# RWKV inverse products on all four array quarters, weight halves in another place, low-rank products as row tiles

**Profile.** One profiled execution on the slowest core, in us unless ns is written; L12 is line 12 of the kernel. 1 busy time (PEld: TensorE's weight loads), 2 busy tenths in 40 slices (PEclk: granted clock), 3 DMA queues, 4 the chain that ended last, 5 costly groups with the idle time before them and its releaser, 6 DMA issues.

```text
span 1265.1 us, 26440 instructions
## 1 busy us (share of the span) xinstructions
PE 1235.9 (98%) x9988; PEld 1108.2 (88%) x9988; DVE 892.9 (71%) x1737; ACT 668.7 (53%) x1281; POOL 240.7 (19%) x358
## 2 busy tenths in 40 slices
PE   7999999999999999999999999999999999999997
PEld 6999999899989988999889977888888977888886
DVE  6778888756766767878746667777746866877744
ACT  5565555544367646666435467434435677443432
POOL 0112222231345202333303000121200100122100
PEclk9999999999999999999999999999999999999999
DMA  8321211115421354554555422545454633445552
GB/s 344 130 101 69 69 68 69 69 68 183 167 86 68 117 186 164 169 194 169 199 195 196 163 100 101 187 179 199 172 196 172 210 122 129 167 177 187 192 187 86
DMA packets 27058, 189.95 MB, mean 150 GB/s; under 512 B 2992, under 2 KB 3248, under 8 KB 4816
## 3 DMA queue, kind: packets, MB, share of 16 engines
q1 hardware_dynamic: 25920, 182.61, 40.2%
q0 software_dynamic: 1040, 5.96, 1.5%
HBM read 186.47 MB, written 1.05 MB: 148 GB/s over the span
## 4 chain that ended last, share of the span: by engine, by line
PE 91%; DVE 3%; ACT 3%; issue 1%; DVEq 1%; DMA 1%; POOLq 0%; POOL 0%; ACTq 0%; SPq 0%
PE ps L620 35%; PE ps L566 16%; PE ps L681 12%; PE ps L683 6%; PE ps L932 3%; PE ps L591 1%; PE ps L764 1%; PE ps L600 1%; PE ps L772 1%; PE ps L1033 1%; PE ps L949 1%; PE ps L1023 1%; PE ps L832 1%; ACT h_both L1521 1%; PE ps L1043 1%
## 5 line engine op out<-in xcount | busy, mean ns | idle before, releaser
L1543 ACT ACTIVATE w_hi<-ring 128x1024 fp32r<-128x1024 f32 x125 | 132.6, 1060 | 292.0 <-PE ps L620 152.8
L2116 DVE TENSOR_TENSOR w_lo<-ring,w_hi 128x1024 fp32r<-128x1024 f32 x125 | 155.4, 1243 | 129.4 <-ACT w_hi L1543 129.2
L681 PE MATMUL ps<-h_both,w_hi 128*128 128x512 f32 x672 | 237.7, 399 | 0.0
L683 PE MATMUL ps<-h_both,w_lo 128*128 128x256 f32 x672 | 188.7, 281 | 0.0
L620 PE MATMUL ps<-h_both,w_hi 128*128 128x256 f32 x912 | 165.7, 284 | 0.8 <-DVE w_lo L2122 0.8
L2122 DVE TENSOR_TENSOR w_lo<-ring,w_hi 128x1024 fp32r<-128x1024 f32 x125 | 157.8, 1262 | 0.0
L681 PEld LDWEIGHTS ps<-h_both,w_hi 128*128 128x128 f32 x672 | 126.3, 188 | 31.4
L566 PE MATMUL ps<-oT_r,ring_r 128*128 128x256 f32 x512 | 144.2, 282 | 0.0
L620 PEld LDWEIGHTS ps<-h_both,w_hi 128*128 128x128 f32 x912 | 142.5, 192 | 1.4 <-DVE w_lo L2122 1.2
L1548 ACT ACTIVATE w_hi<-ring 128x1024 fp32r<-128x1024 f32 x125 | 130.8, 1046 | 0.0
L620 PE MATMUL ps<-h_both,w_lo 128*128 128x256 f32 x456 | 129.0, 283 | 0.0
(11 more groups left out here) (441 smaller groups left out, 2869.9 us busy)
## 6 DMA issues: line engine op xcount, KB each, us to landing
ring<-in_weights SPq DMA_DIRECT2D x170, 1024.0 KB, 4.8
arena<-in_aux POOLq DMA_DIRECT2D x1, 2112.0 KB, 13.3
grow<-in_rows POOLq DMA_DIRECT2D x3, 512.0 KB, 4.8
cst<-in_consts SPq DMA_DIRECT2D x1, 1497.5 KB, 18.2
x<-in_x SPq DMA_DIRECT2D x2, 512.0 KB, 4.5
arena<-in_swbias POOLq DMA_DIRECT2D x1, 1024.0 KB, 10.5
arena<-arena POOLq DMA_DIRECT2D x1, 1024.0 KB, 12.7
out<-xn SPq DMA_DIRECT2D x4, 256.0 KB, 2.2
```

The source lines that it names most:

```text
L681: pe.matmul(bank[:].rearrange("p (a t) -> p a t", a=2), hi, h_both[:, :, k, :], start=k == 0, stop=False)
L683: m = pe.matmul(bank[:, 0:S], lo, h_hi[:, k, :], start=False, stop=k == KT - 1)
L1543: act.activation(w_hi[:, half_of(u0, m), WH:], ring[:, (u0 + m) % RING, WH:], ACT.Copy).then_inc(w_hi_p, 1)
L2116: dve.tensor_tensor(w_lo[:, half_of(u0, m), WH:], ring[:, (u0 + m) % RING, WH:], w_hi[:, half_of(u0, m), WH:].bitcast(F32), ALU.subtract). ...
```

**Starting point.**

| what | value |
|---|---|
| median of 3 runs | 1266.38 us (1266.21 to 1267.42) |
| profiled execution | 1266.9 us, span 1265.1 us |
| TensorE, VectorE, ScalarE, GpSimd busy | 98%, 71%, 53%, 19% of the span |
| window 120 to 160 us (RWKV phases): TensorE, VectorE, ScalarE, GpSimd | 39.88, 32.73, 22.64, 13.57 us of 40 |
| window 200 to 240 us, the same four | 38.47, 33.35, 21.97, 13.62 us of 40 |
| granted clock of TensorE | 0.999 over the span |

**Reference program.**

```python
def wkv7_scan(r, w, k, v, a, b):
    def step(state, inp):
        r_t, w_t, k_t, v_t, a_t, b_t = inp
        sa = jnp.einsum('bhvk,bhk->bhv', state, a_t)
        state = (state * w_t[:, :, None, :] + sa[..., None] * b_t[:, :, None, :]
                 + v_t[..., None] * k_t[:, :, None, :])
        return state, jnp.einsum('bhvk,bhk->bhv', state, r_t)
    ...

def rwkv7_time_mix(z, mu, w0, w2, a0, a2, g2, k_k, k_a, r_k, ln_w, ln_b):
    ...
    z = z + (prev - z) * mu
    r, k, v, wd, ad, gd = split_cols(z, RWKV_SPLIT)
    w_log = -jax.nn.softplus(-(w0 + jnp.tanh(wd) @ w2)) - 0.5
    decay = jnp.exp(-jnp.exp(w_log.astype(f32)))
    a = jax.nn.sigmoid(a0 + ad @ a2)          # wd, ad: 64 columns each
    ...
    y = wkv7_scan(r_h, heads(decay), k_h, v_h, -kk, kk * a_h)
    ...
```

**Modification.** Levels 1 to 3: each level has eight P products, eight Q products and eight Z products. Before, P (own columns) and Q (crossed) alternate on all four quarters, and the Z products follow on two of them. After, half of the P products write crossed columns, to the bank of Q, so that two rounds of P and four rounds of Z beside Q each fill four quarters. ScalarE then copies a shorter straight part and a longer crossed part. Line 874: the two low-rank products with 64 useful rows use 64 rows each, into two banks. ScalarE's first half of unit 2n+8 moves behind the third u, VectorE's first half behind the third state and its second half behind the fourth r.

```diff
--- before.py
+++ after.py
@@ -871,8 +871,9 @@
             def low_rank(m):
 
                 after(pe, pq0_ready, m)
-                pe.matmul(ps[2][:, 0:S], aux[:, m, 0:128], lora[:, 0, :], start=True, stop=True)
-                pe.matmul(ps[2][:, S:2 * S], aux[:, m, 128:256], lora[:, 0, :], start=True, stop=True).then_inc(lr_mm, 1)
+                pe.matmul(ps[2][:, 0:S], aux[0:HD, m, 0:128], lora[0:HD, 0, :], start=True, stop=True).then_inc(lr_mm, 1)
+                pe.matmul(ps[6][:, S:2 * S], aux[HD:P, m, 128:256], lora[HD:P, 0, :],
+                          start=True, stop=True).then_inc(lr_mm, 1)
 
             def center(n):
 
@@ -978,18 +979,30 @@
                 def square_p(own, c):
                     return quarter(own(ps[4])[:, cols[c]], own(q_)[:, c, :], own(p_)[:, c, :])
 
+                def crossed_p(own, other, c):
+                    return quarter(other(ps[5])[:, cols[c - 2]], own(q_)[:, c, :], own(p_)[:, c, :])
+
                 def square_q(own, other, c):
-                    return quarter(other(ps[5])[:, cols[c]], own(p_)[:, c, :], own(q_)[:, c, :])
+                    return quarter(other(ps[5])[:, 2 * CH + c * CH:3 * CH + c * CH], own(p_)[:, c, :], own(q_)[:, c, :])
 
                 def times_z(own, c, bank=6):
                     return quarter(own(ps[bank])[:, cols[c]], own(q_)[:, c, :], own(z_)[:, c, :])
 
-                if lvl < 4:
+                if lvl == 0:
                     for c in range(NC):
                         for own, other in halves:
                             p_last = square_p(own, c)
                             q_last = square_q(own, other, c)
                     p_last.then_inc(pow_p, 1)
+                    q_last.then_inc(pow_q, 1)
+                elif lvl < 4:
+                    for i in range(6):
+                        for own, other in halves:
+                            last = square_p(own, i) if i < 2 else times_z(own, i - 2)
+                            q_last = crossed_p(own, other, i + 2) if i < 2 else square_q(own, other, i - 2)
+                        if i == 1:
+                            last.then_inc(pow_p, 1)
+                    last.then_inc(z_mm, 1)
                     q_last.then_inc(pow_q, 1)
                 elif lvl == 4:
                     for c in range(NC):
@@ -997,11 +1010,6 @@
                             q_last = square_q(own, other, c)
                             z_last = times_z(own, c)
                     q_last.then_inc(pow_q, 1)
-                    z_last.then_inc(z_mm, 1)
-                if lvl in (1, 2, 3):
-                    for c in range(NC):
-                        for own, other in halves:
-                            z_last = times_z(own, c)
                     z_last.then_inc(z_mm, 1)
                 if lvl == 5:
                     for c in range(NC):
@@ -1672,9 +1680,9 @@
 
             def low_rank(m):
 
-                act.wait_ge(lr_mm, m + 1)
+                act.wait_ge(lr_mm, 2 * m + 2)
                 act.activation(th_w, ps[2][:, 0:S], ACT.Tanh, scale=0.5, bias=half[:, m, 0:1])
-                act.activation(th_a, ps[2][:, S:2 * S], ACT.Tanh, scale=0.5, bias=half[:, m, 1:2]).then_inc(lora_out, 1)
+                act.activation(th_a, ps[6][:, S:2 * S], ACT.Tanh, scale=0.5, bias=half[:, m, 1:2]).then_inc(lora_out, 1)
 
             def decays(m):
 
@@ -1702,12 +1710,15 @@
             def take_powers(m, lvl):
 
                 if lvl < 4:
+                    straight = S if lvl == 0 else 2 * CH
                     act.wait_ge(pow_p, 4 * m + lvl + 1)
-                    act.activation(PQ[lvl % 2][:, 0].rearrange("p c t -> p (c t)"), ps[4][:, 0:S],
+                    act.activation(PQ[lvl % 2].rearrange("p w c t -> p (w c t)")[:, 0:straight], ps[4][:, 0:straight],
                                    ACT.Copy).then_inc(pq_ready, 1)
                 act.wait_ge(pow_q, 5 * m + lvl + 1)
+                crossed = slice(2 * CH if 0 < lvl < 4 else S, 2 * S)
                 for own, other in ((slice(0, HD), slice(HD, P)), (slice(HD, P), slice(0, HD))):
-                    ins = act.activation(PQ[lvl % 2][own, 1].rearrange("p c t -> p (c t)"), ps[5][other, 0:S], ACT.Copy)
+                    ins = act.activation(PQ[lvl % 2][own].rearrange("p w c t -> p (w c t)")[:, crossed],
+                                         ps[5][other, crossed.start - 2 * CH:2 * S - 2 * CH], ACT.Copy)
                 ins.then_inc(pq_ready, 1)
 
             def take_u(n, c):
@@ -1786,8 +1797,6 @@
                     take_rk(n + 3)
                 if front:
                     gate_key(n + 2)
-                if 0 <= n < PAIRS - 3:
-                    high_half(2 * n + 8, True)
                 if powers:
                     take_powers(n + 1, 3)
                 if n == -1:
@@ -1797,6 +1806,7 @@
                 if n == PAIRS - 2:
                     high_half(2 * PAIRS + 2, False)
                 if 0 <= n < PAIRS - 3:
+                    high_half(2 * n + 8, True)
                     high_half(2 * n + 8, False)
                 if n == PAIRS - 1:
                     take_query(2)
@@ -2435,18 +2445,20 @@
                 next(steps, None)
                 if powers:
                     add_z(n + 1, 3)
-                if n + 3 < PAIRS:
+                if n == -1:
                     low_half(2 * n + 8, True)
                 if past:
                     take_variance(n - 1)
                 if scan:
                     take_state(n, 2)
                 if 0 <= n < PAIRS - 3:
-                    low_half(2 * n + 8, False)
+                    low_half(2 * n + 8, True)
                 if n == PAIRS - 2:
                     low_half(2 * PAIRS + 2, False)
                 if scan:
                     take_r(n, 3)
+                if 0 <= n < PAIRS - 3:
+                    low_half(2 * n + 8, False)
                 if n == PAIRS - 1:
                     split_one(2 * PAIRS + 4)
                 if powers:
```

**Predicted.** The prediction took TensorE to bound the stage: 3.6 us from shorter levels plus 2.6 us from row tiles, 6.2 us, less 2.5 us of waits on VectorE, net 3.7 us, giving 1262.7 us, range 1258.8 to 1266.3.

**Outcome.** New time over old: 1.0017, so close to no change.

The kernel became slower: 1268.97 us median of 20 runs (1268.14 to 1269.85) against 1266.85 us of 20 runs of the kernel before (1266.08 to 1267.62), a ratio of 1.0017 with a 95% interval of 1.0011 to 1.0024. The forecast was 1262.7 us. The profiled execution took 1269.43 us, span 1267.6 us.

The account below looks back on a forecast made before the run.

Parts of the forecast that it names:

- That TensorE sets the pace of these phases: Window 120 to 160 us: TensorE bounds the stage, busy 39.88 of 40 us, with VectorE busy 32.73.
- The shorter levels: Tail of each level: 0.31 us instead of 0.46, 0.15 us a level, 3.6 us over eight pairs.
- The row tiles: Two low-rank products side by side: 0.21 to 0.43 us saved of a pair's 0.86, about 2.6 us over eight pairs.
- The wait on VectorE: Ahead of the fifth level in five phases: TensorE waits 0.3 us or more, taken as 0.5 us, 2.5 us together.
- The way to the other side: Both halves late and slow beside GpSimd: TensorE waits 1.5 us in each of five phases, about 1267.7 us; chance 0.10.
- ScalarE's longer crossed copies: In each level: copies get longer, but have nearly four microseconds and the earlier weight copy is gone; no cost taken.

**Why the prediction was wrong.**

The forecast was 1262.7 us, a gain of 6.2 us on TensorE's list less 2.5 us of waits on VectorE; measured were 1268.97 us against 1266.85 us before. The main cause of the slowdown is one block of VectorE's order: the second weight half between the fourth r and the sum of the fourth level. It makes TensorE wait twice in a phase, and the forecast counted only the first of the two waits. With the whole order of weight halves (ScalarE's and VectorE's) put back, the kernel took 1265.32 us, and with this one block moved again 1269.32 us, 4.0 us more. The moved halves alone, on the kernel before, made it 1272.67 us against 1267.03 us. With all of the change kept and this half taken at the end of the phase it took 1263.13 us.

The starts of the Gram products with 64 rows (16 records, once a phase) mark the phases. In the four whole phases between the third and the seventh of these starts, the mean length is:

| kernel | us a phase | time |
|---|---|---|
| before | 28.98 | 1266.85 |
| changed | 29.33 | 1268.97 |
| changed, order put back | 28.51 | 1265.32 |
| before, with the moved order alone | 30.06 | 1272.67 |
| changed, order put back but for the second half behind r | 29.35 | 1269.32 |
| changed, second half at the end of the phase | 28.06 | 1263.13 |
| before, with the row tiles alone | 28.94 | 1266.34 |

Point by point:

- **That TensorE sets the pace of these phases** was right with too little care. It was busy 39.88 of 40 us before, but VectorE ended each phase almost together with it. The kernel before, timeline of VectorE in 146 to 160 us (the second weight half ahead of r, and the fifth sum) and then the chain that ended last:

```profile
152.79 1.70 DVE L2103 TENSOR_TENSOR ring_r<-ring,early_r 128x1024 fp32r<-128x1024 f32 x1
...
157.87 0.43 DVE L2355 TENSOR_TENSOR arena<-ps,arena 64x256 f32<-64x256 f32 x1
```

```profile
157.60 0.71 PE ps L566 x6
158.31 0.12 issue
158.44 0.69 PE ps L932 x32
```

  The fifth sum ends at 158.30 us, and TensorE, done with its list at 158.31 us, starts the Gram products at 158.44 us. The program has them wait for all five sums of the pair before (`z_ready, 5 * m`). From the end of the fifth sum to that start it is 0.14 us, as much as in the changed kernel (158.52 to 158.66 us), where TensorE does wait for VectorE. VectorE's list from the fourth r to that sum therefore had no slack left in this phase.

- **The shorter levels** were right in kind and sized too small: 1.08 to 0.86 us a level, 0.22 us against the 0.15 forecast, some 5.3 us over 24 levels.

- **The row tiles** were sized wrong. The pair went from 0.86 to 0.62 us, 0.24 us less and within the 0.21 to 0.43 us expected, but the dense block behind it rose from 0.71 to 0.90 us, so some 0.04 us a phase remain of the 0.33 us taken. With the row tiles alone the kernel took 1266.34 us against 1266.87 us before, no measurable gain. The Trainium skill (TensorEngine Tiling (Array Packing), Key Properties) says that a change of tiling mode drains TensorE; the 0.19 us that the next block lost agree with that.

- **The wait on VectorE** was named with its place and its engine, but it was followed only to the fifth level, as 0.3 us, taken as 0.5 us. This is the step that failed. The half delays everything behind it, two products with the bonus, three products of the front, and the fifth sum in two parts, up to the Gram products. In the phase shown, TensorE waits 0.81 us at the fifth level and again 0.45 us at the Gram products, 1.26 us in place of 0.5 us; over the five phases with a moved half it is 3.2 + 2.2 = 5.4 us in place of 2.5. From the end of the fourth r product to the Gram products it took 4.39 us before (154.05 to 158.44 us) and takes 5.60 us now (153.06 to 158.66 us).

  The first wait was also sized too small. From the end of that r product to the fifth level it is 2.63 us, where 2.1 were summed up: VectorE begins r 0.31 us after the product's end, as the first half holds it up, and the half takes 1.45 us beside GpSimd instead of 1.23. The price of 1.23 us was that of the first half of the kernel before; the second, the one that moved, took 1.70 us in the same trace and already let r start late (154.51 us, with the product done at 154.05). The way to the other side that the prediction named with a chance of 0.10, both halves late and slow beside GpSimd and 1.5 us of waits in each of the five phases, came close: the waits were 1.25 to 1.26 us in three of them, 0.76 and 0.92 us in the first two.

- **The first half** matters in a second way. Behind the third state it leaves VectorE idle for 0.84 and 0.51 us and then holds r up. With it and ScalarE's first half put back, and the second half left behind r, the kernel took 1269.32 us, no gain: the waits on VectorE at the fifth level and the Gram products fell from 6.0 to 4.5 us, and the waits for u rose from 0.9 to 2.8 us. No run moved VectorE's first half alone, so its own cost stays open. In these traces a half is free only where VectorE waits anyway, as ahead of the state and of r in the old order, or during the Gram products.

- **ScalarE's longer crossed copies**, which the prediction held to be harmless behind the moved copy of weights, were so: in the changed kernel TensorE waits 0.9 us for u, against 0.8 us before, and none of it is the third u of the five phases. In the old order it is otherwise. With the order put back TensorE waited 2.9 us for u, and the kernel gained 1.7 us only. The copies of a level grew little (from 0.40 and 0.77 us to 0.29 and 0.99 us, 0.11 us in sum), but ScalarE's weight half and copies ahead of u were the limit as soon as TensorE's level got 0.22 us shorter. With the moved order and VectorE's second half at the end of the phase, those waits are 0.9 us in all and the phase is 0.45 us shorter than with the order put back; 0.31 us of that lie between the start of level 3 and the third state product (3.14 against 2.83 us).

The account for one phase closes: the list is 3 x 0.22 + 0.04 = 0.70 us shorter, waits of some 0.2 us that stood before (0.12 us at the Gram products, 0.08 us at the state) are gone, and 1.26 us of new waits come: 0.36 us longer, where the traces show 29.33 - 28.98 = 0.35 us. From the first to the eighth of the Gram products the changed kernel takes 196.43 us, the kernel before 195.58 us: 0.85 us of the loss. The five phases with a moved half are 1.22 us longer in sum. The phases without one gave little back: the first is 0.28 us shorter and that before the eighth 0.09 us, both with VectorE on their chains before and after.

Some 0.4 us more are lost in the phase behind the eighth Gram products, where no block moved: a weight half ahead of the fourth r, on the chain in both kernels, took 1.75 us where it took 1.23 us before, and the fifth sum there ends 1.33 us later (265.27 against 263.94 us). At 991 us the kernels are still 1.3 us apart. The rest of the 2.1 us is partly TensorE's clock, below: among executions with a mean granted clock of 0.999, the median span is 1266.45 us for the changed kernel (two executions only) and 1264.8 us for the one before (fifteen of 21), 1.65 us apart. Some 0.3 us of that is not accounted for.

**What to carry to other kernels.**

Follow an insertion into an in-order engine's list to the next point at which the bottleneck engine waits for that engine, not only to the first consumer; here the first was the fifth level (0.81 us of wait in the phase shown), and the end of the phase added 0.45 us that the forecast had left out. An engine that is 82% busy can have no slack at all in one stretch, and the place of a 1.2 us filler decides: with the same work 1263.13 us or 1268.97 us. Filler belongs where its engine is seen idling for the bottleneck. A shorter list on the bottleneck engine also takes away slack from the lists beside it: with 0.22 us less in a level, ScalarE's unchanged order came to hold TensorE up.

**What the hardware showed beyond that.**

- A pair of 64-row tiles between full-array products saved 0.24 us itself and cost 0.19 us in the block behind it. The kernel before shows the same of its 64x64 products: six dense products took 0.91 us behind a level and 0.71 us behind a full-array product (165.48 and 167.04 us).
- VectorE's weight half, two inputs in SBUF, took 1.22 to 1.23 us where no GpSimd instruction over 128x256 elements was under way at its start. Behind one that had begun before it and still had 0.37, 0.48, 0.61 and 0.68 us to run, it took 1.45, 1.56, 1.70 and 1.75 us, longer by 0.23 to 0.53 us, each time some 0.14 us less than was left (the first two in the changed kernel in 151.5 to 155 us, the third in the kernel before at 152.79 us, the last in the changed kernel at 260.88 us). Where the half began first (kernel before, 260.08 us, 0.02 us ahead), it took 1.23 us, and the GpSimd instruction 1.79 us, where it took 0.73 us in the changed kernel. The Trainium skill (SBUF — State Buffer, section "SBUF: two separate sides") says that such a VectorE operation and a GpSimd operation that reads SBUF lock each other out of a shared pair of ports, and that the one that starts first keeps them for the whole instruction; these rows agree with that, and no run here took GpSimd's work away.
- The clock fell in a stage that the change does not touch. In the changed kernel's profile TensorE sat idle for 2.27 us before line 764 at 1029 us, and the granted clock of 1030 to 1040 us was 0.83 of 2.4 GHz on the mean, so that the 1.2 GHz level was granted for a part of it. Up to line 620's last product with h_both (991.7 us against 990.4 us) the kernels are 1.3 us apart, at the end of the span 2.5 us. The kernel before had the same idle time (2.26 us) and kept 1.00. Of 20 executions of the changed kernel 18 show a mean of 0.998 or less, of 21 of the kernel before 6. It does not go with the slowdown: with the order put back it is 6 of 11, and with VectorE's second half at the end of the phase, the fastest of all, 6 of 6. Why it is more frequent there is not shown.
